# Order of the first expert loads, and an earlier fill of one passing place

**Profiler page.** The page is one execution under the profiler, slowest core; times in us unless marked ns, Lnnn a source line. Parts: engine busy times, 40 slices in busy tenths (PEclk is TensorE's granted clock), DMA queues, the critical chain, the costliest instruction groups (busy, mean ns, idle before and its releaser), DMA issues.

```text
span 808.2 us, 18204 instructions
## 1 busy us (share of the span) xinstructions
PE 776.5 (96%) x7765; PEld 571.9 (71%) x7765; DVE 372.8 (46%) x722; ACT 293.4 (36%) x584; POOL 71.2 (9%) x96
## 2 busy tenths in 40 slices
PE   8999899999999999999998999999999999999895
PEld 7965779999999999997587986545455545433331
DVE  5788878666666564568787672101010101010110
ACT  7477646555445353445955322110110101010100
POOL 3650020000000000000002310001001000100002
PEclk9999999999999999999998999999999999999998
DMA  9705234555568856251342579999999999999994
GB/s 322 237 2 168 56 106 152 161 180 172 168 188 225 223 144 188 67 165 52 135 159 83 221 306 425 424 424 399 418 419 411 412 411 425 400 426 410 424 423 133
DMA packets 88139, 207.42 MB, mean 257 GB/s; under 512 B 6016, under 2 KB 72320, under 8 KB 75776
## 3 DMA queue, kind: packets, MB, share of 16 engines
q1 hardware_dynamic: 85488, 201.80, 66.9%
q0 software_dynamic: 2000, 3.67, 2.4%
q10 hardware_dynamic: 576, 0.87, 0.4%
HBM read 202.66 MB, written 3.67 MB: 255 GB/s over the span
## 4 chain that ended last, share of the span: by engine, by line
PE 72%; DMA 15%; DVE 8%; SPq 2%; issue 2%; ACT 1%; POOL 0%; ACTq 0%; DVEq 0%; POOLq 0%
PE ps L2682 16%; PE ps L743 12%; PE ps L745 11%; PE ps L744 11%; DMA extra<-in_expert_gate_dram 9%; PE ps L2698 6%; DMA late<-in_expert_down_dram 5%; PE ps L2283 2%; DVE wlo L1526 2%; SPq L872 2%; PE ps L2343 1%; DMA raw<-in_w_in_dram 1%; PE ps L2404 1%; PE ps L2730 1%; PE ps L2302 1%
## 5 line engine op out<-in xcount | busy, mean ns | idle before, releaser
L743 PE MATMUL ps<-uhi,whi 128*128 128x272 f32 (+2 forms) x576 | 168.7, 293 | 0.5 <-DVE wlo L1526 0.5
L745 PE MATMUL ps<-uhi,wlo 128*128 128x272 f32 (+2 forms) x576 | 165.6, 287 | 0.0
L744 PE MATMUL ps<-ulo,whi 128*128 128x272 f32 (+2 forms) x576 | 165.1, 287 | 0.0
L1526 DVE TENSOR_TENSOR wlo<-raw,whi 128x1024 fp32r<-128x1024 f32 (+2 forms) x106 | 132.3, 1265 | 45.6 <-ACT whi L1078 44.0
L1078 ACT ACTIVATE whi<-raw 128x1024 fp32r<-128x1024 f32 (+2 forms) x106 | 112.2, 1079 | 58.7 <-PE ps L745 53.5
L743 PEld LDWEIGHTS ps<-uhi,whi 128*128 128x128 f32 (+1 forms) x576 | 107.8, 187 | 4.1 <-issue 2.2
L744 PEld LDWEIGHTS ps<-ulo,whi 128*128 128x128 f32 (+1 forms) x576 | 108.1, 188 | 0.5
L745 PEld LDWEIGHTS ps<-uhi,wlo 128*128 128x128 f32 (+1 forms) x576 | 107.9, 187 | 0.0
L2682 PE MATMUL ps<-extra,xs 128*32 128x352 f32 x1120 | 85.3, 459 | 2.2 <-DMA extra<-in_expert_gate_dram 1.9
L2071 DVE SCALAR_TENSOR_TENSOR hact<-sg,slotg,ps 128x352 f32<-128x352 f32 x20 | 10.5, 577 | 157.6 <-PE ps L2682 157.6
L2682 PEld LDWEIGHTS ps<-extra,xs 128*32 128x32 f32 x1120 | 42.1, 110 | 43.9 <-issue 8.8
(11 more groups left out here) (349 smaller groups left out, 1195.1 us busy)
## 6 DMA issues: line engine op xcount, KB each, us to landing
raw<-in_expert_up_dram SPq DMA_DIRECT2D x15, 1408.0 KB, 25.7
extra<-in_expert_up_dram SPq DMA_DIRECT2D x14, 1408.0 KB
extra<-in_expert_gate_dram SPq DMA_DIRECT2D x14, 1408.0 KB, 21.4
late<-in_expert_gate_dram SPq DMA_DIRECT2D x14, 1408.0 KB
raw<-in_expert_down_dram SPq DMA_DIRECT2D x8, 1536.0 KB, 27.0
raw<-in_ffn_w_gate_dram SPq DMA_DIRECT2D x11, 1024.0 KB, 5.3
raw<-in_ffn_w_up_dram SPq DMA_DIRECT2D x11, 1024.0 KB, 5.3
raw<-in_ffn_w_down_dram SPq DMA_DIRECT2D x8, 1408.0 KB, 7.0
```

The source lines that it names most:

```text
L743: pe.matmul(dst, wh, xh, start=start, stop=False, skip_group_check=True)
L744: pe.matmul(dst, wh, xl, start=False, stop=False, skip_group_check=True)
L745: return pe.matmul(dst, wl, xh, start=False, stop=stop, skip_group_check=True)
L1526: dve.tensor_tensor(placed(wlo, s, src), src, placed(whi, s, src).bitcast(F32), ALU.subtract).then_inc(lo_done, 1)
```

**Old kernel.**

| what | value |
|---|---|
| measured | 809.53 us median (807.83 to 809.92) |
| profiled execution, span on the page | 808.2 us |
| TensorE (PE) busy | 776.5 us (96%) |
| HBM read | 202.66 MB, 255 GB/s over the span |
| moved in the slices from about 420 us, GB/s | 83 221 306 425 424 424 399 418 419 411 412 411 425 400 426 410 424 423 133 |
| busy share of the DMA engines there, tenths | 2 5 7 9 9 9 9 9 9 9 9 9 9 9 9 9 9 9 4 |
| end of the chain: load of `extra` | 709.74 us, 39.38 us long |
| end of the chain: load of `late` | 760.66 us, 36.38 us long |
| end of the chain: last 16 matmuls | 797.09 us, 1.97 us long |

**Computes.**

```python
def moe_swiglu(x, w_router, w_g, w_u, w_d):
    ...
    top_val, top_idx = lax.top_k(logits, TOP_K)      # TOP_K = 2, N_EXPERTS = 8
    ...
    for e in range(N_EXPERTS):
        h = jax.nn.silu(xt @ w_g[e]) * (xt @ w_u[e])
        out = out + (gates[:, e:e + 1] * h) @ w_d[e]
```

**Modification.** The loads go out in the order of a new list: gate 0, up 0, down 0, gate 1, then as before. TensorE's order is the same. `temp` takes the third load (it was the eighth), and its wait is now for the last block of attention values (`"o", 2`) of the second layer's mixer instead of the last block of its output projection (`"wo", KD - 1`). Places that come free are still handed on in the order in which TensorE uses chunks, `temp` left out.

```diff
-PLACE = [SPARE, 0, 1, 2, 3, 4, 5, TEMP, 6, 7, LATE, LATE + 1, END]
-FIRST = len(PLACE)
-HELD = [None] * FIRST
-for _n in range(N_PASS):
-    if len(PLACE) < N_PASS and PLACE[_n] != TEMP:
-        HELD.append(_n)
-        PLACE.append(PLACE[_n])
-TURN = [PLACE[:_n].count(PLACE[_n]) + 1 for _n in range(N_PASS)]
+LOADS = [*range(8), *range(12, 16), *range(8, 12), *range(16, N_PASS)]
+OPENING = [SPARE, 0, TEMP, 1, 2, 3, 4, 5, 6, 7, LATE, LATE + 1, END]
+PLACE, TURN, HELD, _use = [None] * N_PASS, [0] * N_PASS, [None] * N_PASS, 0
+for _at, _n in enumerate(LOADS):
+    if _at < len(OPENING):
+        PLACE[_n] = OPENING[_at]
+    else:
+        while PLACE[_use] == TEMP:
+            _use += 1
+        PLACE[_n], HELD[_n] = PLACE[_use], _use
+        _use += 1
+    TURN[_n] = PLACE.count(PLACE[_n])
...
-            for n in range(1, N_PASS):
+            for n in LOADS[1:]:
                 what, i = WEIGHTS[n // 4]
-                if n <= RAW:
-                    freed(n, need_lo=MOES0 + 2 * (n - RAW))
-                elif n < FIRST:
-                    if PLACE[n] in (RAW, RAW + 1):
+                if HELD[n] is None:
+                    if PLACE[n] < RAW:
+                        freed(n, need_lo=MOES0 + 2 * (PLACE[n] + 1 - RAW))
+                    elif PLACE[n] in (RAW, RAW + 1):
                         freed(n, need_filled=B[1, "wo", 5].ready())
-                    elif PLACE[n] < LATE or PLACE[n] == TEMP:
+                    elif PLACE[n] == TEMP:
+                        freed(n, need_filled=B[1, "o", 2].ready())
+                    elif PLACE[n] < LATE:
                         freed(n, need_filled=B[1, "wo", KD - 1].ready())
                     elif PLACE[n] == LATE:
                         freed(n, need_filled=B["ht", 1, 1].ready())
```

**Forecast.** The load queue sets the end behind about 480 us: 3.4 + 3.6 = about 7 us of earlier loading comes back as idle time, leaving 1.7 us (532.1 to 530.4), so 807.8 us, range 805.0 to 810.3.

**Effect.** Run time stayed within half a per cent, up by 0.31%.

The changed kernel took 811.94 us (median of 20 runs, 809.99 to 813.48) beside 809.87 us before (20 runs): ratio 1.0031, 95% interval 1.0022 to 1.0039. By this ratio that is 2.5 us slower, where 1.7 us faster was forecast; the ratio is not the quotient of the two medians, which lie 2.1 us apart. The profiled execution has a span of 811.0 us.

The account below looks back on a forecast made before the run.

Parts of the forecast that it names:

- What bounds the end: Behind about 480 us the load queue sets the end, which moves by the stream's lead less later idle time.
- The gaps that are filled: Transfer gaps at 450 to 455 and 475 to 480 us take loads: 3.4 + 3.6 = about 7 us earlier loading.
- The lead comes back as idle time: The stream runs dry at about 500 us and stands until 507; the 7 us come back as idle time.
- Four loads: The load from 493.86 us waits until about 507; the three behind it move to about 510.5, 514 and 517.6.
- the landing of the fourth late load: The load issued at about 517.6 us lands 6.0 us later without a queue, at 523.6.
- the load that was to land at 530.4 us: Two more loads of 3.4 us after 523.6 us bring the load that landed at 532.1 us before to 530.4.
- The forecast gain of 1.7 us: The gain that lasts after the idle time: the same load lands at 530.4 us, before at 532.1.
- The strongest rival: Hidden state's store holds the in-order queue beyond 507 us; four loads some 3 us late, 812.5 us; chance of slower 0.11.

**Why the prediction was wrong.**

**The main cause.** The changed kernel takes 2.5 us more (ratio 1.0031, interval 1.0022 to 1.0039) because the passing place, which is filled once and not again, is now used up third instead of eighth. The place drops out of the rotation five uses earlier, so the next expert's four up chunks each wait for one more release by TensorE. The stream of loads, which ran ahead, is almost out of work by then, the four loads go out one at a time, 3.5 us apart, and the stream falls below its rate: 240 GB/s at 505 to 510 us and 316 at 515 to 520, where before it moved 429 and 420. With the passing place filled just as early, in the same new order, but holding the last up chunk of the first expert so that it drops out eighth, the kernel took 809.35 us beside 810.24 (ratio 0.9992, 0.9976 to 1.0008): the loss is gone, and the intervals do not meet.

What else the loss needs is less sure. Dropping out early on the kernel before cost nothing measurable (1.0003, 0.9986 to 1.0020), and so did filling early without dropping out early (1.0000, 0.9985 to 1.0015). Both together in the old order gave 1.0023 (1.0006 to 1.0039), but there the early fill gained no lead (SyncE waited 14.3 us instead of 7.9 us for the expert's number), and this interval overlaps that of the early drop-out alone. So the early drop-out is shown as a cause; how much of the loss also needs the lead, or the wait for the store told below, stays open.

**What bounds the end: right.** The prediction said that the load queue sets the end and that only the stream's lead counts. The last load landed at 800.12 us in place of 797.04 and the end followed.

**The gaps that are filled: right in kind.** The stretch from 475 to 480 us rose from a share of 0.28 to 1.00, and from 440 to 480 us the loads moved 3.6 MB more. The passing load went at 441.59 us and ran ahead of the gap at 450 to 455 us, which stayed empty (0.03).

**The lead comes back as idle time: right, but too small and not where it was put.** The forecast let the stream run dry at about 500 us and stand until 507, when the next place comes free. It stood at 490 to 495 us (128 GB/s), behind the store, and again at 505 to 510 us; between 495 and 505 us it was full. Four loads did move to the next release (508.17, 511.7, 515.3, 518.8 us). But between 480 and 540 us the stream lost 3.6 MB, all that it had won up to 480 us.

**The step that failed: the landing of the fourth late load.** The sum let it land 6.0 us after issue, the time of one load into an empty queue, and took the 9.6 us of the kernel before for that plus a queue that could be won. The four loads landed 5.8, 5.7, 8.8 and 8.9 us after issue: the fourth at 518.81 + 8.9 = 527.7 us in place of 523.6, of which 1.2 us is a later start of TensorE's work in this execution and 2.9 us the wrong term. The slip is the third load's, which landed 6.6 us after the second; the fourth only followed it. With the passing place changed alone, in the old order, it was 6.4, 6.5, 9.4 and 9.3 us. The two loads behind the fourth then landed 3.4 us apart each, as the sum had it, so the load that was to land at 530.4 us, and did at 532.1 us in the kernel before, landed at 534.4 us. Counted from the start of the first expert's up chunks, the loads are 1.1 us late there and 1.9 us at the end; where the other 0.7 us come in, no run isolates. Even with an unbroken queue at 505 to 510 us (early fill, new order, no early drop-out) the same slip came one release later, and the lead brought no gain beyond the uncertainty. The forecast gain of 1.7 us became a loss.

**The strongest rival: seen, and not the main cause.** It said that the store of the hidden state, now among the loads, would hold the in-order queue beyond 507 us and end at 812.5 us. The store did slow down, from 6.1 to 12.8 us, and SyncE waited 12.8 us for it, but only until 492.3 us. With the new order alone the wait was 15.3 us and the time 809.93 us (ratio 1.0003, 0.9987 to 1.0018). With the store's load moved two places back in the changed kernel the wait fell to 4.1 us and the rest of the stream went from 490 to 495 us to 500 to 506 us; that took 809.65 us (ratio 1.0010, 0.9994 to 1.0026), which is not told apart from the changed kernel with certainty. So the wait costs nothing measurable without the early drop-out; with it, it may add a share: 0.7 us by the one trace, 1.7 us by the two ratios (1.0031 and 1.0010), whose intervals overlap.

The Trainium skill, "DMA: Bandwidth & Descriptors", section "Issuing engines are not separate DMA queues", says that transfers started by different engines run on the same 16 DMA engines and interleave there. The trace agrees: the store issued by GpSimd took 6.1 us with the loads at rest and 12.8 us among those issued by SyncE.

**What to carry to other kernels.**

A buffer that leaves a rotation after one use should hold the chunk that is used last among the opening ones: early filling and late use are separate choices. Loading ahead wins only up to the next release that the ring of buffers allows; before counting a filled gap as gain, find the release at which the stream will run dry. And take the time of a load in a train from loads in a train, not from a single load into an empty queue.

**What the runs showed of the hardware that was not expected.**

Loads of 1,408 KB issued 3.5 us apart into an emptied queue do not keep the pace of the first. The first two landed 5.7 to 6.5 us after issue, the third and fourth 8.8 to 9.4 us, in the changed kernel and with the passing place changed alone, though 1,408 KB are 3.4 us at the 424 GB/s of a full queue. Between the landings of the second (517.45 us) and the third (524.05 us) lie 6.6 us in the changed kernel.

The step from one landing to the next (the last semaphore increment of each load in the traces) tells this apart from the time in the queue. From the second of these up chunks on, over seven loads, its largest is 3.4 us in the kernel before and with the early fill alone, 3.9 us with the early drop-out alone and 4.2 us with the new order alone; it is 5.8 us in the changed kernel with the store's load moved back, 6.5 us with the passing place changed alone, and 6.6 us in the changed kernel with and without the early drop-out. In each of the last four one load fell back by 2.4 to 3.2 us, having been issued with one load still on its way; in the first four kernels it was two or more. But the second load of the changed kernel had only one ahead of it too, and landed 3.5 us after the first. So why one load falls back stays open; no run isolates it.

The section "Why a DMA increments its semaphore by 16 and not by 1" of the same page of the Trainium skill, "DMA: Bandwidth & Descriptors", says that a transfer counts as landed only when every DMA engine that carries it is done. The trace of the changed kernel has sixteen increments for each of these loads: those of the first lie between 513.42 and 513.96 us, those of the third between 520.66 and 524.05 us. So the engines finished the third load up to 3.4 us apart; what set them apart is not shown.
